# Attention by pairs of heads, forget logits inside a projection group, four split buffers, and the gate-up bias split later

**Profiler page.** One profiled execution on the slowest core, in us unless ns is written; L12 is line 12 of the kernel. 1 busy time (PEld: TensorE's weight loads), 2 busy tenths in 40 slices (PEclk: granted clock), 3 DMA queues, 4 the chain that ended last, 5 costly groups with the idle time before them and its releaser, 6 DMA issues.

```text
span 1156.5 us, 13791 instructions
## 1 busy us (share of the span) xinstructions
PE 1082.8 (94%) x5658; PEld 542.3 (47%) x5658; DVE 272.7 (24%) x562; ACT 199.3 (17%) x382; POOL 69.9 (6%) x98
## 2 busy tenths in 40 slices
PE   8999999999999999999898989999999898989896
PEld 7988998633333334333333333333333333333332
DVE  4367657511111112111111121111111111111112
ACT  5354555300000001100000000000000000000002
POOL 2044703000000000000000000000000000000000
PEclk9899999999999999999999979999999999999999
DMA  9972554399999999999999999999999999999994
GB/s 329 386 287 74 174 176 162 146 372 429 428 427 429 427 430 429 428 427 427 431 428 427 428 430 427 427 429 427 427 429 431 427 428 428 430 428 428 428 429 168
DMA packets 43456, 437.25 MB, mean 378 GB/s; under 512 B 5248, under 2 KB 5248, under 8 KB 18752
## 3 DMA queue, kind: packets, MB, share of 16 engines
q1 hardware_dynamic: 42864, 434.71, 90.1%
q0 software_dynamic: 560, 2.10, 0.6%
HBM read 435.75 MB, written 1.05 MB: 378 GB/s over the span
## 4 chain that ended last, share of the span: by engine, by line
PE 62%; DMA 29%; DVE 4%; ACT 2%; issue 1%; POOL 0%; SPq 0%; DVEq 0%; ACTq 0%
DMA ring<-in_w_gate_up 29%; PE ps L1287 24%; PE ps L1305 13%; PE ps L1110 10%; PE ps L1272 4%; PE ps L1259 3%; PE ps L1102 2%; ACT act_T L747 1%; PE ps L1327 1%; PE ps L1205 1%; PE ps L1120 1%; PE ps L1293 1%; DMA g_mix_b<-in_g_mix 1%; DVE act_sb L1004 0%; DVE swi L1001 0%
## 5 line engine op out<-in xcount | busy, mean ns | idle before, releaser
L1287 PE MATMUL ps<-ring,xsT 128*64 128x512 f32 x2048 | 459.7, 597 | 29.6 <-DMA ring<-in_w_gate_up 27.1
L1287 PEld LDWEIGHTS ps<-ring,xsT 128*64 128x64 f32 x2048 | 145.1, 137 | 312.0 <-issue 261.7
L1305 PE MATMUL ps<-ring,act_T 128*64 128x512 f32 x1024 | 226.8, 595 | 22.2 <-ACT act_T L747 22.2
L1305 PEld LDWEIGHTS ps<-ring,act_T 128*64 128x64 f32 x1024 | 71.3, 137 | 155.6 <-issue 134.8
L998 DVE TENSOR_SCALAR glu<-ps 128x512 f32<-128x512 f32 x32 | 22.1, 692 | 453.1 <-PE ps L1287 453.1
L1110 PE MATMUL ps<-hT,w_high 128*128 128x256 f32 x576 | 108.1, 289 | 0.4 <-DVEq L842 0.4
L744 ACT ACTIVATE sig<-glu 128x512 f32<-128x512 f32 x32 | 20.2, 630 | 511.7 <-DVE glu L998 511.7
L797 DVE TENSOR_TENSOR w_low<-ring,w_high 128x512 fp32r<-128x512 f32 x111 | 82.2, 745 | 64.3 <-ACT w_high L619 63.9
L1007 DVE COPY ys<-ps 64x512 f32<-64x512 f32 x32 | 22.2, 694 | 312.0 <-PE ps L1305 312.0
L1110 PEld LDWEIGHTS ps<-hT,w_high 128*128 128x128 f32 x576 | 91.4, 195 | 2.3 <-issue 1.1
L1110 PE MATMUL ps<-hT,w_low 128*128 128x256 f32 x288 | 82.3, 286 | 0.0
(11 more groups left out here) (239 smaller groups left out, 622.9 us busy)
## 6 DMA issues: line engine op xcount, KB each, us to landing
ring<-in_w_gate_up SPq DMA_DIRECT2D x128, 2048.0 KB, 29.8
ring<-in_w_down SPq DMA_DIRECT2D x64, 2048.0 KB, 33.5
ring<-in_w_in SPq DMA_DIRECT2D x20, 1024.0 KB, 14.4
ring<-in_w_out SPq DMA_DIRECT2D x4, 1024.0 KB, 4.8
ring<-in_w_conv_o SPq DMA_DIRECT2D x2, 1024.0 KB, 14.2
ring<-in_w_attn_o SPq DMA_DIRECT2D x2, 1024.0 KB, 9.0
x_res<-in_x SPq DMA_DIRECT2D x2, 512.0 KB, 3.8
out<-h_tok SPq DMA_DIRECT2D x4, 256.0 KB, 2.0
```

The source lines that it names most:

```text
L1287: ins = pe.matmul(bank[lo:lo + 64, :], xsT[parity][:, k, stationary], ring[:, u % NSLOT, 512 * g:512 * g + 512], start=(k == 0), stop=(k = ...
L1305: ins = pe.matmul(ps[7][64 * half:64 * half + 64, :], act_T[:, lo:lo + 64], w[:, 512 * half:512 * half + 512], start=(k == 0), stop=(k == ...
```

**Old kernel.**

| what | value |
|---|---|
| time, median of 3 runs | 1159.22 us (1157.08 to 1159.89) |
| the profiled execution | 1158.29 us, span 1156.5 us, mean clock 0.987 |
| busy PE, PEld | 1082.8 us (94%), 542.3 us (47%) |
| busy DVE, ACT, POOL | 272.7 us (24%), 199.3 us (17%), 69.9 us (6%) |
| DMA | 437.25 MB, mean 378 GB/s |
| chain that ended last | PE 62%, DMA 29%, DVE 4%, ACT 2% |

**Task.**

```python
def forgetting_attention(q, k, v, logf):
    ...
    c = jnp.cumsum(logf, axis=1).transpose(0, 2, 1)
    ...
        s = jnp.einsum('bhqd,bhkd->bhqk', qi, kh).astype(jnp.float32) * scale
        s = s + (ci[..., :, None] - c[:, :, None, :])
        s = jnp.where(key_pos[None, :] <= q_pos[:, None], s, -jnp.inf)
        p = jax.nn.softmax(s, axis=-1).astype(vh.dtype)
        return jnp.einsum('bhqk,bhkd->bhqd', p, vh)
...
def moe_ffn(h, w_router, b_router, w_gate_up, b_gate_up, w_down, b_down):
    logits = (h @ w_router + b_router).astype(jnp.float32)
    top_val, top_idx = lax.top_k(logits, TOP_K)
    gates = jax.nn.softmax(top_val, axis=-1)
    ...
        gu = xb @ w_gate_up[e] + b_gate_up[e]
        x_glu, x_lin = jnp.split(gu, 2, axis=-1)
        x_glu = jnp.minimum(x_glu, SWIGLU_LIMIT)
        x_lin = jnp.clip(x_lin, -SWIGLU_LIMIT, SWIGLU_LIMIT)
        act = (x_glu * jax.nn.sigmoid(SWIGLU_ALPHA * x_glu)) * (x_lin + 1.0)
        return act @ w_down[e] + b_down[e]
...
def reference(x, g_mix, w_in, conv_w, b_f, w_conv_o, w_attn_o, w_out, g_ffn, w_router, b_router, w_gate_up, b_gate_up, w_down, b_down, g_final):
        h = rmsnorm(x, g_mix)
        u = h @ w_in
        cb, cc, cx, q, k, v, fl, gc, ga = split_cols(u)
        y_conv = short_gated_conv(cb, cc, cx, conv_w) @ w_conv_o
        logf = jax.nn.log_sigmoid((fl + b_f).astype(jnp.float32))
        o = forgetting_attention(q.reshape(hs), k.reshape(hs), v.reshape(hs), logf)
        y_attn = o @ w_attn_o
        mixed = jax.nn.sigmoid(gc) * y_conv + jax.nn.sigmoid(ga) * y_attn
        x = x + mixed @ w_out
        h2 = rmsnorm(x, g_ffn).reshape(Bsz * S, D)
        x = x + moe_ffn(h2, w_router, b_router, w_gate_up, b_gate_up, w_down, b_down).reshape(Bsz, S, D)
    return rmsnorm(x, g_final)
```

**Change tried.**

- Attention goes by pairs of heads, a pair every four chunks. The four score matmuls of a pair alternate between rows 0 to 63 and 64 to 127 of the array, one bank per head holds both query tiles (384 columns), and the forget term is added with one matmul of 384 columns for each head. The value matmuls of the two heads alternate between column halves.
- On VectorE and ScalarE the softmax is done for a pair: the exponentials one chunk, the scaling two chunks behind the scores, in place in `p_sb`.
- The 48 forget matmuls stand inside group 1 (k), six to a chunk, two behind each of the first three column blocks. The cumulative sum moves from chunk 18 to chunk 21.
- Four split buffers (NSPLIT 4). `w` grows from 4 to 8 KB, the probabilities get 6 KB of their own, and the 8 KB of `braw`, where the gate-up bias was staged, go.
- The gate-up bias is staged in 4 KB of the area `cc`, in two halves. Its place in GpSimd's program moves from behind the convolution to behind the router's load, and VectorE waits for it ahead of the last part of `x2T`.

```diff
-NSPLIT = 3
-
-HEAD_0, HEAD_STEP = 34, 2
-TURN_AT, VALUES_AT = 4, 9
-CUMSUM_AT = 18
+NSPLIT = 4
+
+PAIRS = HEADS // 2
+PAIR_0, PAIR_STEP = 34, 4
+EXP_AT, SCALE_AT, TURN_AT, VALUES_AT = 1, 2, 5, 8
+FORGET_GROUP = 1
+CUMSUM_AT = 21
...
-        for name, size in (("ring", NSLOT * 8), ("x", 8), ("h", 8), ("w", 4), ("hT", 16), ("qk", 8), ("v", 4),
-                           ("cc", 4), ("u", 5), ("gc", 8), ("ga", 8), ("bias", 4), ("braw", 8)):
+        for name, size in (("ring", NSLOT * 8), ("x", 8), ("h", 8), ("w", 8), ("hT", 16), ("qk", 8), ("v", 4),
+                           ("cc", 4), ("u", 5), ("gc", 8), ("ga", 8), ("bias", 4), ("att", 6)):
...
+        w_at = [("w", 0), ("w", 4 * KB), ("h", 0), ("h", 4 * KB)]
...
+        TILE = [slice(0, P), slice(P, 3 * P)]
+        p_sb = [at(f"p_sb{i}", "att", 3072 * i, [P, 2, 3 * P]) for i in range(2)]
+        pT_sb = [at(f"pT_sb{i}", "ga", 5 * KB + 1536 * i, [P, 3 * P]) for i in range(2)]
...
-            step(pool.tensor_copy(neg_c[32:32 + HEADS, :], c_mid[:, :]))
-            pool.tensor_copy(neg_c[64:64 + HEADS, :], c_rest[:, :]).then_inc(neg_c_ready, 1)
+            step(pool.tensor_copy(neg_c[32:32 + HEADS, TILE[1]], c_mid[:, :]))
+            step(pool.tensor_copy(neg_c[64:64 + HEADS, TILE[1]], c_rest[:, :]))
+            pool.tensor_copy(neg_c[:, TILE[0]], neg_c[:, P:2 * P]).then_inc(neg_c_ready, 1)
...
-            for piece in range(3):
-                pool.dma_start(bias_rest[E * piece:E * piece + E, :], b_gate_up).then_inc(bgu_loaded, 16)
-            pool.wait_ge(bgu_loaded, 16 * 3)
-            for q in range(4):
-                cols = slice(512 * q, 512 * q + 512)
-                step(pool.tensor_copy(bias_gu[:, cols], bias_rest[:, cols]))
-                for rows in (2 * E, E):
-                    step(pool.tensor_tensor(bias_rest[0:rows, cols], bias_rest[0:rows, cols], bias_gu[0:rows, cols],
-                                            ALU.subtract))
-                    step(pool.tensor_copy(bias_gu[0:rows, cols], bias_rest[0:rows, cols]))
-            pool.nop().then_inc(bias_ready, 1)
-
-            pool.wait_ge(pv_done, HEADS)
+            pool.wait_ge(pv_done, PAIRS)
             pool.dma_start(g_ffn_b[:, :], g_ffn.rearrange("(a n) -> a n", a=1).broadcast_to([P, D]))\
                 .then_inc(gffn_loaded, 16)
             pool.wait_ge(chunk_used, last_chunk(group("yc", 1)) + 1)
             pool.dma_start(w_rt[:, :, :], w_router.rearrange("(k p) n -> p k n", p=P)).then_inc(wrt_loaded, 16)
             pool.dma_start(g_ffn_col[:, :], g_ffn_cols).then_inc(wrt_loaded, 16)
+
+            for half in range(2):
+                for piece in range(3):
+                    pool.dma_start(bias_rest[E * piece:E * piece + E, :], b_gate_up[:, FF * half:FF * half + FF])\
+                        .then_inc(bgu_loaded, 16)
+                pool.wait_ge(bgu_loaded, 16 * 3 * (half + 1))
+                for q in range(2):
+                    rest, cols = slice(512 * q, 512 * q + 512), slice(FF * half + 512 * q, FF * half + 512 * q + 512)
+                    step(pool.tensor_copy(bias_gu[:, cols], bias_rest[:, rest]))
+                    for rows in (2 * E, E):
+                        step(pool.tensor_tensor(bias_rest[0:rows, rest], bias_rest[0:rows, rest], bias_gu[0:rows, cols],
+                                                ALU.subtract))
+                        step(pool.tensor_copy(bias_gu[0:rows, cols], bias_rest[0:rows, rest]))
+            pool.nop().then_inc(bias_ready, 1)
 
             for half in range(2):
                 for b in range(2):
...
-                h, off = divmod(c - HEAD_0 - TURN_AT - NSPLIT, HEAD_STEP)
-                if off == 0 and 0 <= h < HEADS:
+                p, off = divmod(c - PAIR_0 - TURN_AT - NSPLIT, PAIR_STEP)
+                if off in (0, 1) and 0 <= p < PAIRS:
+                    h = 2 * p + off
                     act.wait_ge(probs_turned, h + 1)
-                    if h >= 2:
-                        act.wait_ge(pv_done, h - 1)
-                    act.copy(pT_sb[h % 2][:, :], ps[6][:, 0:3 * P]).then_inc(probsT_ready, 1)
-                h, off = divmod(c - HEAD_0 - NSPLIT, HEAD_STEP)
-                if off == 0 and 0 <= h < HEADS:
-                    for t in range(NT):
-                        w = P * (t + 1)
-                        act.wait_ge(negmax_ready, NT * h + t + 1)
-                        if h >= 2:
-                            act.wait_ge(probs_turned, h - 1)
-                        act.activation(p_sb[h % 2][t][:, 0:w], s_sb[t][:, 0:w], ACT.Exp, bias=negmax[:, t:t + 1],
-                                       accum_out=psum_row[:, t:t + 1]).then_inc(exp_ready, 1)
-                h, off = divmod(c - HEAD_0 - VALUES_AT - NSPLIT + 1, HEAD_STEP)
-                if off == 0 and 0 <= h < HEADS and h % 2 == 1:
-                    act.wait_ge(pv_done, h + 1)
-                    act.copy(oT[0][:, h // 2, :], ps[7][:, 0:SEQ]).then_inc(ohigh_ready, 1)
+                    if p >= 1:
+                        act.wait_ge(pv_done, p)
+                    act.copy(pT_sb[off][:, :], ps[6][:, 0:3 * P]).then_inc(probsT_ready, 1)
+                p, off = divmod(c - PAIR_0 - NSPLIT - EXP_AT, PAIR_STEP)
+                if off == 0 and 0 <= p < PAIRS:
+                    act.wait_ge(negmax_ready, NT * p + NT)
+                    for i in range(2):
+                        for t in range(NT):
+                            act.activation(p_sb[p % 2][:, i, TILE[t]], p_sb[p % 2][:, i, TILE[t]], ACT.Exp,
+                                           bias=negmax[:, t, i:i + 1],
+                                           accum_out=psum_row[:, t, i:i + 1]).then_inc(exp_ready, 1)
+                p, off = divmod(c - PAIR_0 - VALUES_AT - NSPLIT, PAIR_STEP)
+                if off == 0 and 0 <= p < PAIRS:
+                    act.wait_ge(pv_done, p + 1)
+                    act.copy(oT[0][:, p, :], ps[7][:, 0:SEQ]).then_inc(ohigh_ready, 1)
...
-                if c == last_chunk(0) + NSPLIT:
+                if c == last_chunk(FORGET_GROUP) + NSPLIT:
...
-                h, off = divmod(c - HEAD_0 - NSPLIT, HEAD_STEP)
-                if off == 0 and 0 <= h < HEADS:
+                                             in1=neg_c[0:HEADS, TILE[1]], op0=ALU.mult, op1=ALU.subtract).then_inc(cumsum_read, 1)
+                p, off = divmod(c - PAIR_0 - NSPLIT, PAIR_STEP)
+                if off == 0 and 0 <= p < PAIRS:
+                    if p >= 2:
+                        dve.wait_ge(probs_turned, 2 * (p - 1))
+                    for i in range(2):
+                        dve.wait_ge(scores_ready, 2 * p + i + 1)
+                        for t in range(NT):
+                            w = P * (t + 1)
+                            dve.scalar_tensor_tensor(out=p_sb[p % 2][:, i, TILE[t]], in0=ps[4 + i][:, TILE[t]],
+                                                     scalar=c_q[:, t, 2 * p + i:2 * p + i + 1],
+                                                     in1=causal[:, 2 * P - w:2 * P], op0=ALU.add, op1=ALU.add)\
+                               .then_inc(scores_read, 1)
+                    dve.wait_ge(scores_read, 4 * p + 4)
                     for t in range(NT):
-                        u, w = NT * h + t, P * (t + 1)
-                        dve.wait_ge(scores_ready, u + 1)
-                        dve.scalar_tensor_tensor(out=s_sb[t][:, 0:w], in0=ps[4 + t][:, 0:w], scalar=c_q[:, t, h:h + 1],
-                                                 in1=causal[:, 2 * P - w:2 * P], op0=ALU.add, op1=ALU.add)\
-                           .then_inc(scores_read, 1)
-                        dve.wait_ge(scores_read, u + 1)
-                        dve.tensor_reduce(negmax[:, t:t + 1], s_sb[t][:, 0:w], AX.X, ALU.max, negate=True)\
+                        dve.tensor_reduce(negmax[:, t, :], p_sb[p % 2][:, :, TILE[t]], AX.X, ALU.max, negate=True)\
                            .then_inc(negmax_ready, 1)
-                h, off = divmod(c - HEAD_0 - NSPLIT - 1, HEAD_STEP)
-                if off == 0 and 0 <= h < HEADS:
+                p, off = divmod(c - PAIR_0 - NSPLIT - SCALE_AT, PAIR_STEP)
+                if off == 0 and 0 <= p < PAIRS:
+                    dve.wait_ge(exp_ready, 4 * p + 4)
+                    step(dve.reciprocal(prec[:, :, :], psum_row[:, :, :]))
                     for t in range(NT):
-                        u, w = NT * h + t, P * (t + 1)
-                        dve.wait_ge(exp_ready, u + 1)
-                        step(dve.reciprocal(prec[:, t:t + 1], psum_row[:, t:t + 1]))
-                        probs = p_sb[h % 2][t][:, 0:w]
-                        dve.tensor_scalar(probs, probs, prec[:, t:t + 1], None, ALU.mult)\
-                           .then_inc(probs_ready, 1)
-                h, off = divmod(c - HEAD_0 - VALUES_AT - NSPLIT + 1, HEAD_STEP)
-                if off == 0 and 0 <= h < HEADS and h % 2 == 1:
-                    dve.wait_ge(ohigh_ready, h // 2 + 1)
```

(148 more changed lines are left out.)

**Effect.** The edit hardly moved the run time (+0.45%).

The changed kernel takes 1163.52 us, the median of 5 runs (1161.81 to 1164.88), against 1158.62 us for the kernel before in the same series (1156.56 to 1159.89). The ratio is 1.0045, with a 95% interval of 1.0032 to 1.0058: slower by 4.9 us, where 14 were forecast.

A forecast was written before the change was run, and what follows sets the result against it. Fixed-length expert loop (ring refilled at about 428 GB/s) behind a TensorE-bound mixer, whose changes reach the end in full: 1159.2 - 11 (TensorE gain) + 23.5 (stall) + 2 (slow clock) = 1173.7 us. Predicted 1173 us, range 1164 to 1181.

The forecast's parts named there:

- this mechanism: GpSimd's bias splitting, moved behind the router's load, delays the branch merges; TensorE stalls 23.5 us at the output projection.
- the bias work: GpSimd behind the router's load: splitting the gate-up bias in two halves, second load and wait included, about 31 us.
- the gain of the mixer: TensorE ahead of the expert loop: forget matmuls, clock and paired attention together save about 11 us.
- the mixer's time reaches the end one for one: Expert loop has fixed length, so a microsecond won or lost in the mixer moves its start and end equally.
- the way to the other side: Bias work only about 20 us, pairing saves all, 14 us in all; stall 12 us, kernel about 1157 us; faster 0.04.
- The forget matmuls: TensorE, 24.6 to 32.1 us: moved among projections, 2 us saved there and 2.6 us on the clock.
- The pairs: Attention on TensorE: paired scores and values overlap, saving most of half of their 17 us, 5 to 7 us.
- The slow clock behind the wait: TensorE after the output projection's stall: an estimated 2 us lost to slow clock.

**Why the prediction missed its range, and where it was right.**

**The main cause of the slowdown.** GpSimd runs its program in order, and the change put the splitting of the gate-up bias between the router's load and the additions `gate_c + gate_a`, which the output projection needs. TensorE waits 20.8 us there. Moved late alone, in the kernel before, this block costs 20.4 us (1178.06 against 1157.63 us). Put back early in the changed kernel, and staged in the probabilities' area, it turns 4.9 us of loss into 15.8 us of gain (1141.85 us). The prediction named this mechanism, its place and its sign. The steps that failed are sizes: the bias work was put 3.5 us too long, the gain of the mixer ahead of it 2.3 us too small, and what follows the wait some 3 us too dear. All three err to the same side, so the forecast was 14 us of loss and 4.9 were measured: 1163.5 us lies just below the range of 1164 to 1181.

**That the mixer's time reaches the end one for one** held up to the last task of the expert loop, but not behind it. From the loop's first matmul to the bias matmul of its last task all six kernels take 895.4 to 896.2 us. The loop starts 5.6 us later in the changed kernel (its first matmul at 233.65 against 228.05 us). But behind the last bias matmul the changed kernel takes 30.7 us and the kernel before 32.3, so the profiled spans lie only 3.5 us apart (1160.0 against 1156.5 us); the medians lie 4.9 apart. Without the late bias the loop starts 20.8 us earlier than in the changed kernel, the span is 21.0 us shorter, and the median falls by 21.7 us.

**The bias work was put too long.** The prediction took 31 us for it and a first merge 32.5 us behind the router's load. The work took 27.2 us, and the merge came 28.9 us behind. The splitting itself, without loads, took 18.3 us where it had taken 22.4 at its old time. The first load took 5.0 us for 5.9. The second load cost 3.9 us with the gap ahead of it, more than the 2.6 that 31 us leave for it. The splitting is shorter because its instructions are: the subtraction of 32 x 512 took 1.49 us before, beside VectorE's steady stream, and 1.14 to 1.16 us where VectorE stood in the same wait. The two kernels with the late bias agree in that; in the changed kernel with the bias early again it took 1.49 to 1.54 us in three of its four places. No run changed VectorE's load and nothing else, so the neighbour as the reason is argued from this agreement. The Trainium skill, page "SBUF — State Buffer", section "SBUF: two separate sides", says that of the engines only VectorE and GpSimd share a port pair, which one of them holds for a whole instruction while the other waits; for VectorE this goes for a fast two-port mode, and for an operation with two inputs in SBUF beside a GpSimd operation that reads SBUF. The `w_low` subtractions have two such inputs, and the trace agrees in the direction, with 0.35 us on that instruction. The output projection started at 192.68 us, 32.0 us behind the router's load where 35.5 were forecast, so this step was 3.5 us too long. The prediction had itself named faster work beside an idle VectorE, but only as the way to the other side, and took the durations of the busy stretch for the sum.

**The gain on TensorE was put at 11 us and was 13.3** up to the router's load (160.71 against 174.00 us). These starts, in us from single profiles, show its parts:

| kernel | first projection matmul | first scores | router's load | output projection | expert loop |
|---|---|---|---|---|---|
| before | 12.98 | 74.87 | 174.00 | 185.88 | 228.05 |
| changed | 13.45 | 71.09 | 160.71 | 192.68 | 233.65 |
| changed, bias early | 13.65 | 71.27 | 160.87 | 171.99 | 212.85 |
| the same, three buffers | 12.87 | 71.94 | 162.87 | 174.75 | 215.93 |
| before, forget matmuls inside group 1 | 13.68 | 72.74 | 171.85 | 183.73 | 226.38 |
| before, bias late | 13.30 | 73.60 | 172.74 | 204.66 | 246.60 |

- The forget matmuls were put at 4.6 us, 2.6 of them on the clock. The clock did stay full between 24 and 42 us. Before, it was still full when the block of forget matmuls began at 24.6 us, and about 0.5 (1.2 GHz) only from 27 to 36 us. From the first projection matmul to the first scores it took 61.9 us before, and 59.1 us in both kernels with three buffers and the forget matmuls inside group 1, so the move is worth 2.8 us there. With four buffers it took 57.6 us, twice: with three, a wait of 1.7 us for `w_low` behind the log-sigmoid eats the rest. Alone in the kernel before, this part moved the time by 0.1 us (1157.53 against 1157.63), since the end of that program grew.
- The pairs were put at 5 to 7 us. From the first scores to the router's load the kernel before takes 99.1 us, the one with pairs, the bias early and three buffers 90.9, and the changed kernel 89.6. So the pairs are worth some 8.2 us; no run has them alone. The starts agree: scores took 1.25 us a head and take 1.05 us a pair, values took 0.8 us a head and take 0.8 us a pair, which makes 8 x 2.05 us against 4 x 1.85, some 9 us. The assumption that matmuls on separate halves of the array overlap was right, and nearly in full. The Trainium skill, page "TensorE: Matmul & The Clock Gate", section "Part 3: Packing small matmuls — row/col tiling", says that matmuls at separate positions run concurrently in the array; the trace agrees, 2.4 us of busy time for the score matmuls of 256 columns where there were 5.6.
- The fourth buffer was left out of the sum, which puts it at nothing. It is worth 3.5 us of the time (1145.32 us with three against 1141.85 with four, both with the bias early), and between the first projection matmul and the router's load it saves 2.8 us.

**The slow clock behind the wait** was put at 2 us. The clock was 0.50 while TensorE stood and came back some 3 us after it started, at 195.7 us. The matmuls in those 3.0 us took 1.7 us in the kernel before, so this cost 1.3 us. Against it, a wait of 1.2 us for `w_low` in the same projection was gone, and the gathering ahead of the expert loop took 1 us less (its matmuls 4.0 us against 5.0), since the clock's slow stretch fell earlier.

Taken together, in microseconds to the start of the expert loop: 13.3 won up to the router's load, 20.1 lost from there to the output projection (32.0 against 11.9), 1.2 won behind it, so 5.6 lost. The forecast was 14.5: the bias work 3.5 too long, the mixer's gain 2.3 too small, and some 3 for the clock and the small waits. The end of the program took off another 1.5, which the forecast did not have at all.

**What to carry to other kernels.**

An engine's program is a queue. When a block of work moves in it, ask what stands behind the block and who waits for that, not only who needs the block's result: here 27 us of GpSimd work, first needed by TensorE at 240 us, stood ahead of an addition of 1.3 us that TensorE's output projection needed 12 us behind the router's load. When such work has to leave its buffer, look first for an area that is free at the old time (the probabilities' own area was, from 113 us on) before giving it a later time. And a duration read beside a busy neighbour need not hold in a stretch where the neighbour stands still: here 1.49 us became 1.14. Take it from there as a range.

**What was not expected of the hardware.**

TensorE's last combination of the experts, eight matmuls, has a gap in some of these programs and not in others. Its timeline, first of the kernel before, then of the changed one:

```profile
1145.05 1.10 PE L1272 MATMUL ps<-ys,back 128*128 128x512 f32 x2 [0.89 <-DVE ys L1007]
...
1147.43 2.84 PE L1272 MATMUL ps<-ys,back 128*128 128x512 f32 x6 [1.28 <-issue]
```

```profile
1150.08 3.67 PE L1288 MATMUL ps<-ys,back 128*128 128x512 f32 x8 [0.89 <-DVE ys L1017]
```

The gap is 1.28 us in the kernel before, 1.91 with the bias late, and 1.56 with only the forget matmuls moved, where the seven matmuls behind it also took 4.86 us; the three kernels with paired attention have none. It ends with nothing that the profile names. From the last task's bias matmul to the end of the span the unpaired kernels take 32.3 to 33.9 us, the paired ones 30.7, so 1.5 us or more of what the paired kernels win over the others arises some 900 us behind the attention. TensorE's program has 8 matmuls fewer with pairs; that the position of the code makes the gap is an idea that no run here tried.

The clock's slow stretches also fall differently from program to program. In the kernel before the forget block cost a clock of 0.86 and 0.63 in the windows of 20 to 30 and 30 to 40 us; in the one with only the bias late, where this part of the program is the same, it was 0.94 and 0.72. Its first scores came 60.3 us behind its first projection matmul and not 61.9, and 1.3 us earlier on the timeline, though nothing that was changed had run by then; the router's load came 1.3 us earlier too. So a difference of one or two microseconds between single profiles carries no cause by itself, unless it comes again, as the 59.1 and the 57.6 us did in two kernels each.
